# A 128-byte pad in front of the weights' buffers of a TensorE-bound two-block model kernel

## What was changed

An unused buffer of 32 float32 elements, 128 bytes in each partition, is allocated ahead of `weights_high`. All buffers from there to the start of the arena begin 128 bytes later, `weights_high` and `weights_low` among them; `act_high`, `act_low` and `weights_raw` stay. The arena is 32 elements shorter, so that it ends where it did.

```diff
         HH = sb("act_high", [P, KT, L], F32R)
         HL = sb("act_low", [P, KT, L], F32R)
         RAW = sb("weights_raw", [P, 3, 2 * L])
+        sb("before_weights_high", [P, 32])
         WH = sb("weights_high", [P, 3, 2 * L], F32R)
         WL = sb("weights_low", [P, 3, 2 * L], F32R)
         OUTB = sb("stream_out", [P, 4, L])
@@
         GLUB = sb("glu_bias", [P, KT])
-        ARENA_N = 20032
+        ARENA_N = 20000
         ARENA = sb("arena", [P, ARENA_N])
```

## What the kernel has to compute

```python
def layer_ab(x, norm_g, w_in, ..., w_out):
    h = rms_norm(x, norm_g)
    g_q, g_k, ... = jnp.split(h @ w_in, split_idx, axis=-1)      # 2048 x 7192
    ...                                     # gated linear attention and forgetting attention
    return x + jnp.concatenate([o_gla, o_fox], axis=-1) @ w_out

def layer_c(x, norm_g, w_in, ..., glu_w, glu_b, w_out):
    u, gate = jnp.split(rms_norm(x, norm_g) @ w_in, 2, axis=-1)  # 2048 x 4096
    ...                                                          # S5 state space model
    z = z * jax.nn.sigmoid(z @ glu_w + glu_b)
    return x + (z * jax.nn.silu(gate)) @ w_out

def second_block(x, norm_w, w_in, ...):
    for l in range(2):
        proj = jnp.einsum("bsd,de->bse", rmsnorm(x, norm_w[l]), w_in[l])   # 2048 x 6160
        ...                                 # SSD, convolution and differential attention
        x = x + jnp.einsum("bse,ed->bsd", y, w_out[l])
    return x
```

## The kernel as it stood

| what | value |
|---|---|
| time, median of 3 runs | 3,270.59 us (3,270.38 to 3,272.62) |
| the profiled execution's own time, its span | 3,274.4 us, 3,272.6 us |
| PE busy | 3,250.9 us, 99%, 15,826 matmuls |
| PEld busy | 2,643.6 us, 81% |
| DVE busy | 2,089.6 us, 64% |
| ACT busy | 1,268.8 us, 39% |
| POOL busy | 141.8 us, 4% |
| granted TensorE clock | 0.998 |

### One profiled run, no edit

One profiled execution on the slowest core, in us unless ns is written; L12 is line 12 of the kernel. 1 busy time (PEld: TensorE's weight loads), 2 busy tenths in 40 slices (PEclk: granted clock), 3 DMA queues, 4 the chain that ended last, 5 costly groups with the idle time before them and its releaser, 6 DMA issues.

```text
span 3272.6 us, 43047 instructions
## 1 busy us (share of the span) xinstructions
PE 3250.9 (99%) x15826; PEld 2643.6 (81%) x15826; DVE 2089.6 (64%) x3172; ACT 1268.8 (39%) x1987; POOL 141.8 (4%) x116
## 2 busy tenths in 40 slices
PE   8999999999999999999999999999999999999999
PEld 7888888787888888888878887787778888778777
DVE  5665656687776566534264776677757477676863
ACT  4333324445443345523132224524534222642641
POOL 3000000001020000000020000000002000000000
PEclk9999999999999999999999999999999999999999
DMA  5333436677776676746453454545547354555445
GB/s 178 123 124 109 136 125 196 213 247 264 253 277 203 196 223 191 249 174 212 148 179 106 148 171 148 187 146 177 186 170 255 109 171 132 188 166 180 172 163 203
DMA packets 302097, 588.83 MB, mean 180 GB/s; under 512 B 64280, under 2 KB 111128, under 8 KB 301888
## 3 DMA queue, kind: packets, MB, share of 16 engines
q1 hardware_dynamic: 301888, 586.09, 53.7%
HBM read 453.77 MB, written 132.20 MB: 179 GB/s over the span
## 4 chain that ended last, share of the span: by engine, by line
PE 93%; DVE 3%; ACT 1%; DVEq 1%; DMA 1%; issue 1%; SPq 0%; ACTq 0%
PE bank L561 70%; PE bank L560 13%; PE bank L2007 1%; PE bank L1102 1%; PE bank L738 1%; PE bank L1132 1%; PE bank L1422 1%; PE bank L1453 1%; PE bank L1608 0%; PE bank L1597 0%; PE bank L2328 0%; DVEq L2638 0%; PE bank L1007 0%; PE bank L1610 0%; PE bank L2358 0%
## 5 line engine op out<-in xcount | busy, mean ns | idle before, releaser
L561 PE MATMUL bank<-act_high,weights_high 128*128 128x512 f32 x3584 | 1424.7, 398 | 14.7 <-DVE act_low L544 11.3
L561 PE MATMUL bank<-act_low,weights_high 128*128 128x512 f32 x3584 | 1401.6, 391 | 0.0
L473 DVE TENSOR_TENSOR weights_low<-weights_raw,weights_high 128x1024 fp32r<-128x1024 f32 x528 | 654.4, 1240 | 724.5 <-ACT weights_high L404 711.2
L404 ACT ACTIVATE weights_high<-weights_raw 128x1024 fp32r<-128x1024 f32 x528 | 557.5, 1057 | 1416.3 <-PE bank L561 1206.8
L561 PE MATMUL bank<-act_high,weights_low 128*128 128x512 f32 x3584 | 963.0, 389 | 0.0
L561 PEld LDWEIGHTS bank<-act_high,weights_high 128*128 128x128 f32 x3584 | 676.1, 189 | 163.8 <-DVE act_low L544 11.3
L561 PEld LDWEIGHTS bank<-act_low,weights_high 128*128 128x128 f32 x3584 | 676.2, 189 | 136.2 <-issue 1.2
L561 PEld LDWEIGHTS bank<-act_high,weights_low 128*128 128x128 f32 x3584 | 672.7, 188 | 140.1
L560 PE MATMUL bank<-weights_high,act_high 128*128 128x512 f32 x640 | 253.1, 396 | 0.0
L560 PE MATMUL bank<-weights_high,act_low 128*128 128x512 f32 x640 | 249.4, 390 | 0.0
L2105 DVE SCALAR_TENSOR_TENSOR residual_in<-residual_in,arena 128x512 f32<-128x512 f32 x240 | 181.2, 755 | 20.3 <-issue 1.5
(11 more groups left out here) (323 smaller groups left out, 2484.2 us busy)
## 6 DMA issues: line engine op xcount, KB each, us to landing
weights_raw<-in_w_all SPq DMA_DIRECT2D x528, 512.0 KB, 3.5
convert_in<-mix SPq DMA_DIRECT2D x80, 256.0 KB, 4.4
fm_b<-stream_out SPq DMA_DIRECT2D x72, 256.0 KB, 3.3
mix<-arena SPq DMA_DIRECT2D x64, 256.0 KB, 3.1
x_part<-stream_out SPq DMA_DIRECT2D x48, 256.0 KB, 4.4
residual_in<-x_part SPq DMA_DIRECT2D x48, 256.0 KB, 5.4
x<-stream_out SPq DMA_DIRECT2D x48, 256.0 KB, 5.2
convert_in<-x SPq DMA_DIRECT2D x48, 256.0 KB, 4.0
```

The lines of the kernel that those rows point to most:

```text
L404: e.activation(WH[:, t % 3, :], RAW[:, t % 3, :], ACT.Copy).then_inc(wh_ready, 1)
L473: e.tensor_tensor(WL[:, t % 3, :], RAW[:, t % 3, :], WH[:, t % 3, :].bitcast(F32), ALU.subtract).then_inc(wl_ready, 1)
L561: return e.matmul(bank[s][:, :], a[:, s * P:(s + 1) * P], h, start=start, stop=stop)
```

## Expected

The prediction took TensorE, 99% busy, as the bound through the pace of 12,672 large products. Its likeliest case kept that pace, 3,270 us, between a gain of up to 170 us and a cost of 94 us; range 3,140 to 3,300 us.

## On the chip

New time over old: 1.0187, so slower.

| what | before | after |
|---|---|---|
| time, median | 3,271.91 us (5 runs) | 3,333.37 us (3,331.53 to 3,334.76, 5 runs) |
| ratio | | 1.0187, 95% interval 1.0176 to 1.0198 |
| span of the profiled execution | 3,272.6 us | 3,333.0 us |
| PE busy | 3,250.9 us | 3,316.0 us |
| PE idle (span less busy) | 21.7 us | 17.0 us |

The kernel became slower by 61.5 us, 1.9%. The change adds a line ahead of the code, so line 561 is now 562, line 560 is 561 and line 738 is 739.

What follows compares the result with a forecast made beforehand.

Steps and rivals of the forecast that it cites:

- Where the bound lies: Whole kernel: TensorE 99% busy, so only the pace of 12,672 large weight products moves the end by more than a few microseconds.
- That the place counts: Line 738, same shape, stationary tile 80 bytes or somewhat more past a 256 multiple: 234.1 ns a product, 7.4 ns more.
- which side 128 bytes fall on: Large products: whether a 128-byte offset speeds or slows them; the forecast said the sign can't be read off.
- full coincidence is the likelier worst case: Large products: operands beginning at the same place within 256 bytes are likelier the slowest, hence a lean to gains.
- its likeliest case: Large products: 128 bytes keep the pace, 3,270 us; chance of within 0.2%, 0.37.
- The forecast's way to the other side: Large products: any operand offset costs line 738's 7.4 ns, 94 us over 12,672, so 3,364 us; chance of slower 0.25.
- that row: Line 738, the small projection: 32 products take 7.49 us, 234.1 ns each, 7.4 ns more than the large ones.
- an idea that no row supported: Large products: equal places may cause the extra 13.4 ns, and 128 bytes may part the two reads.
- The upper gain: Large products: 128 bytes part the reads fully, up to 170 us go, 3,100 us; chance of faster 0.38.
- A fixed price of the weight load: Large products: the 13.4 ns above 213.3 ns are the weight load's fixed price, so nothing changes.

## Afterwards

### Why the prediction was wrong

The time was forecast at 3,270 us with a range to 3,300 us; it was 3,333.37 us.

**The main cause.** The weights' buffers no longer begin at the same place as the activations' within 256 bytes, and TensorE reads both at once: it loads the stationary tile of the next product while it streams the moving operand of this one. With the weights 128 bytes away from the activations within 256 bytes, a long run of products takes 232.4 to 233.3 ns a piece in place of 226.7. From start to start the 12,672 large products fill 2,927.5 us before and 2,988.9 us after, 61.4 us more, and they are 88% of the chain of waits of the kernel after. The distance between the operands is shown to be the cause: with activations and weights both moved by 128 bytes the kernel took 3,270.0 us, with the weights moved by 256 bytes 3,271.6 us, with only the buffers behind the weights moved 3,270.9 us, and with the activations moved in place of the weights 3,334.7 us.

**Where the bound lies: right.** The forecast held that only the pace of the large products can move the end by much, and that buffers that VectorE and ScalarE use cost nothing at the end by their place. PE stayed 99% busy, and moving those buffers alone left the time within 0.1%.

**That the place counts: right.** A small projection with the same shapes, whose stationary tile began 80 bytes or somewhat more past a multiple of 256, ran at 234.1 ns a product before, and the forecast took the extra 7.4 ns as a sign that an offset has a price. The price of the large products bears this out. For the small projection itself it isn't shown: no run put it on a multiple of 256, and at 144 and 208 bytes it took 233.1 ns, only 1.0 ns less.

**The step that failed: which side 128 bytes fall on.** A product took 226.7 ns before, 13.4 ns more than 512 columns at 2.4 GHz. The forecast saw these as something that the equal places might cause ("full coincidence is the likelier worst case"), put the cost of 128 bytes at nothing in its likeliest case, 3,270 us, and leaned to gains. The runs show the reverse: equal places were the fastest of all that were tried, and 128 bytes cost 61.5 us. The measured paces, by how far the loaded tile lies past the streaming one within 256 bytes:

| distance, bytes | ns a product |
|---|---|
| 0 | 226.7 |
| 64 | 233.3 |
| 80 or somewhat more (small projection) | 234.1 |
| 128 | 232.4 (two stretches of 336), 233.3 (1,200 undisturbed products of the longest) |
| 144 or somewhat more (small projection) | 233.1 |
| 192 | 229.0 |
| 208 or somewhat more (small projection) | 233.1 |

The rows of the two kinds of product don't form one curve (229.0 ns at 192 bytes, 233.1 at 208), and why stays open.

The forecast's way to the other side was that every product pays the 7.4 ns of the small projection, 94 us in all. It was right in direction, and the change cost two thirds of it: the long stretches became slower by 5.5 ns a product where 336 follow on each other (76.22 and 78.08 us) and by 6.6 ns in the undisturbed part of the longest, and all 12,672 by 4.8 ns on average. A part of the difference is that the slower pace hides waits: TensorE's idle time fell by 4.7 us. The rest was not split. The chance of slower, 0.25, and the range that ended at 3,300 us gave that row too little weight against an idea that no row supported.

**The other two mechanisms of the forecast.** The upper gain, 170 us by removing the 13.4 ns, did not appear at any distance tried. A fixed price of the weight load, by which nothing would have changed, is not the whole account, as the pace moved with the place alone. Whether the 13.4 ns that remain at equal places are such a price was not isolated and stays open.

**What "the pace" is.** With equal places the starts lie 226 or 227 ns apart. At 128 bytes they swing, 229 or 230 and 237 or 238 ns in turn, or in longer patterns up to 241 ns. With only the low parts of the weights moved, a third of the products, the kernel took 3,300.0 us, 28.4 us more where a proportional share of the whole 61.5 us is 20.5; part of the excess is products after a moved block, of which the first three take 231 to 233 ns where the weights are the moving operand. That run also bears on which pair counts: in units where the weights stand still the slow time begins one product early, while the moved tile is being loaded.

The Trainium skill, TensorE: Matmul & The Clock Gate, section "Step-by-step: what each phase is for", states that TensorE has two independent read ports on SBUF, one for the streaming operand and one for the weight load. The runs here do not agree with full independence: the pace of a long stretch changes by up to 6.6 ns (226.7 to 233.3 ns) with nothing but the distance between what the two read. The same page, section "Back-to-back issue gap", gives 512/2.4 + 2.5, about 216 ns, for an isolated product of 512 columns. No run here has one alone; with a new weight load for each product the fastest long stretch is 226.7 ns a product.

What lies beneath, for instance whether the two reads meet in the same part of the memory, is an inference: no run here shows it. Shown is that the pace depends on the distance. Its sign and the moment at which it acts rest on one run each: the sign on the run with a 64-byte pad, in which products that load the weights and products that load the activations part, the moment on the run with only the low parts moved.

### What to carry to other kernels

Where TensorE is the bound and each product of 128x128 by 128x512 loads a tile, as here, keep the stationary and the moving buffers at the same place within 256 bytes: count the bytes of the small buffers allocated between them, since in this kernel two of 48 and 32 bytes shift all behind them. Read the pace as the length of a long stretch divided by its products, and compare it with other products of the same shape at other addresses: here such a neighbour gave the right sign and a size that was half too large (94 us for 61.5). It deserved more weight than an idea of how the memory ought to work.

### What the runs showed of the hardware

- A weight load and the stream beside it are not free of each other: of the places tried, equal ones within 256 bytes gave 226.7 ns, others 229.0 to 234.1 ns, for products of 128x128 by 128x512 in float32r at a granted clock of 1.00.
- The direction seems to count, from one run with a 64-byte pad: where the weights were the loaded tile and lay 64 bytes past the streaming activations a product cost 6.6 ns more, and where the roles were swapped, so that the loaded tile lay 64 bytes ahead, 2.3 ns more.
- Both operands 128 bytes off a multiple of 256, or the weights moved by a whole 256 bytes, changed nothing that could be measured.
- The pace has a memory of a few products: behind a block of eight with misplaced weights as the moving operand the next three still took 231 to 233 ns, and the fourth 227.
- A slower product doesn't cost its whole excess where it hides a wait: a run of 1,608 products took 7.3 us longer from first start to last (368.2 and 375.5 us), 4.5 ns each, though 1,200 undisturbed ones in it went from 226.7 to 233.3 ns each. The faster kernel stood idle in it for 1.7 us, and about 2 us after it its granted clock was 0.50, with seven products 427 ns apart; the slower kernel had neither.
